# Gate and up of a dense feed-forward: x's high and low parts together past one stationary weight tile, in two halves of a PSUM bank

**Profile.** How to read it: one execution, slowest core, us unless ns; L and a number is a source line. 1 busy time by engine, 2 the same in 40 slices (tenths; PEclk the granted TensorE clock), 3 DMA queues, 4 the chain that set the end, 5 groups by cost and what they waited for, 6 DMA issues and landing times.

```text
span 1805.2 us, 24383 instructions
## 1 busy us (share of the span) xinstructions
PE 1772.5 (98%) x9397; PEld 1514.6 (84%) x9397; DVE 1368.5 (76%) x1282; ACT 1067.9 (59%) x914; POOL 53.4 (3%) x88
## 2 busy tenths in 40 slices
PE   8999999999999999998999999999999999999997
PEld 7998888999999988877888888888888888888885
DVE  7677557554556775676888988988888888888887
ACT  4543444343336434445677777776686776866774
POOL 2000000200000000004000000000000000000100
PEclk9999999999999999998999999999999999999999
DMA  6544445965545454456999999999999999999994
GB/s 219 186 147 159 138 149 187 362 199 187 187 148 180 147 163 129 163 202 226 389 376 381 379 366 393 375 374 385 368 384 382 369 388 376 376 382 365 392 395 152
DMA packets 246811, 506.64 MB, mean 281 GB/s; under 512 B 11344, under 2 KB 64720, under 8 KB 246736
## 3 DMA queue, kind: packets, MB, share of 16 engines
q1 hardware_dynamic: 241376, 486.20, 75.2%
q0 software_dynamic: 4352, 15.74, 2.3%
q10 hardware_dynamic: 1008, 3.67, 0.5%
HBM read 489.85 MB, written 15.73 MB: 280 GB/s over the span
## 4 chain that ended last, share of the span: by engine, by line
PE 89%; ACT 4%; DVE 4%; issue 2%; DMA 1%; POOL 0%; ACTq 0%; SPq 0%; DVEq 0%; POOLq 0%
PE ps L1038 27%; PE ps L1040 27%; PE ps L1039 27%; PE ps L1044 4%; ACT w_hi_new L771 2%; DVE w_lo L1516 1%; PE ps L1400 1%; ACT w_hi L771 1%; PE ps L1266 1%; DVE w_lo L1511 1%; DMA raw<-in_w_mem_kv_dram 0%; PE ps L1217 0%; DMA raw_new<-in_moe_w_down_dram 0%; PE ps L1376 0%; PE ps L1060 0%
## 5 line engine op out<-in xcount | busy, mean ns | idle before, releaser
L771 ACT ACTIVATE w_hi<-raw 128x2048 fp32r<-128x2048 f32 x316 | 589.5, 1896 | 125.1 <-PE ps L1040 80.8
L1516 DVE TENSOR_TENSOR w_lo<-raw,w_hi 128x2048 fp32r<-128x2048 f32 x192 | 433.2, 2286 | 63.7 <-ACT w_hi L771 63.6
L1511 DVE TENSOR_TENSOR w_lo<-raw,w_hi 128x2048 fp32r<-128x2048 f32 x121 | 277.0, 2291 | 176.5 <-ACT w_hi L771 176.1
L1039 PE MATMUL ps<-w_lo,xe_hi 128*128 128x512 f32 x640 | 249.1, 389 | 0.0
L1516 DVE TENSOR_TENSOR w_lo_new<-raw_new,w_hi_new 128x2048 fp32r<-128x2048 f32 x96 | 217.0, 2286 | 29.0 <-ACT w_hi_new L771 29.0
L1038 PE MATMUL ps<-xT_hi,w_hi 128*128 128x256 f32 x736 | 211.6, 288 | 0.0
L1039 PE MATMUL ps<-xT_lo,w_hi 128*128 128x256 f32 x736 | 208.2, 283 | 0.0
L1040 PE MATMUL ps<-xT_hi,w_lo 128*128 128x256 f32 x736 | 208.2, 283 | 0.0
L1038 PE MATMUL ps<-w_hi,xe_hi 128*128 128x512 f32 x480 | 190.7, 397 | 1.6 <-DVE w_lo L1516 1.6
L1040 PE MATMUL ps<-w_hi,xe_lo 128*128 128x512 f32 x480 | 187.2, 390 | 0.0
L771 ACT ACTIVATE w_hi_new<-raw_new 128x2048 fp32r<-128x2048 f32 x96 | 179.7, 1913 | 6.8 <-DMA raw_new<-in_moe_w_down_dram 5.6
(11 more groups left out here) (336 smaller groups left out, 2984.4 us busy)
## 6 DMA issues: line engine op xcount, KB each, us to landing
raw<-in_moe_w_up_dram SPq DMA_DIRECT2D x96, 1024.0 KB, 5.6
raw<-in_moe_w_down_dram SPq DMA_DIRECT2D x80, 1024.0 KB, 5.0
raw<-in_moe_w_gate_dram SPq DMA_DIRECT2D x64, 1024.0 KB, 6.3
raw<-in_w_in_dram SPq DMA_DIRECT2D x62, 1024.0 KB, 5.1
raw_new<-in_moe_w_gate_dram SPq DMA_DIRECT2D x48, 1024.0 KB, 5.1
raw_new<-in_moe_w_down_dram SPq DMA_DIRECT2D x32, 1024.0 KB, 7.3
raw_new<-in_moe_w_up_dram SPq DMA_DIRECT2D x16, 1024.0 KB, 5.9
raw<-in_ffn_w_gate_dram SPq DMA_DIRECT2D x11, 1024.0 KB, 5.2
```

Of the source, the lines that this page charges most:

```text
L771: return eng.activation(dst, src, func, **kw)
L1039: eng.matmul(dst, a[0], b[1], start=False, stop=False)
L1511: tt(lo[c % RAW][:, 0:kt * n_], raw[c % RAW][:, 0:kt * n_], hi[c % HI][:, 0:kt * n_].bitcast(f32), ALU.subtract).then_inc(lo_done, 1)
L1516: tt(lo_moe[m % MRAW][:, :], raw_moe[m % MRAW][:, :], hi_moe[m % MHI][:, :].bitcast(f32), ALU.subtract)\
```

**Starting point.**

- median of 3 runs: 1802.97 us (1802.16 to 1803.7)
- the profiled execution: 1806.97 us
- its span: 1805.2 us
- mean granted TensorE clock: 0.992
- TensorE matmul busy: 1772.5 us (98%)
- VectorE busy: 1368.5 us (76%)
- ScalarE busy: 1067.9 us (59%)
- DMA, mean over the span: 281 GB/s

**Reference program.**

```python
def _swiglu(u, wg, wu, wd):
    return (jax.nn.silu(u @ wg) * (u @ wu)) @ wd
...
        u = _rmsnorm(x, norm_ffn[layer])
        if layer % 2 == 0:
            x = x + _swiglu(u, ffn_w_gate[layer // 2], ffn_w_up[layer // 2], ffn_w_down[layer // 2])
        else:
            x = x + _moe_swiglu(u, moe_router[layer // 2], moe_w_gate[layer // 2], moe_w_up[layer // 2], moe_w_down[layer // 2])
```

**Modification.** The high and low parts of x become two halves of one tensor. In gate and up, the high weight tile meets both parts in one matmul of 512 moving columns, which puts high by high in the first half of a bank and high by low in the second; the low weight tile then adds its 256 columns to the first half. Each column tile takes a bank of its own, so gate has banks 0 and 1 and up has banks 2 and 3. VectorE adds the two halves of each bank as it reads them, the silu works in place on that sum in SBUF, and the product of gate and up reads SBUF.

```diff
-        xthi = at("xT_hi", [P, KT, S], f32r)
-        xtlo = at("xT_lo", [P, KT, S], f32r)
+        xT2 = at("xT_parts", [P, 2, KT, S], f32r)
+        xthi, xtlo = xT2[:, 0, :, :], xT2[:, 1, :, :]
...
@@ ScalarE, gate @@
-                    eng.wait_ge(chunk_used, a["c"] + 1)
-                    if p >= 2:
-                        eng.wait_ge(hid_done, p - 1)
-                    act(sg[:, p % 2, :], ps[:, (2 * p) % 4, :], ACT.Silu).then_inc(silu_done, 1)
+                    eng.wait_ge(gate_sum, p + 1)
+                    act(sg[:, p % 2, :], sg[:, p % 2, :], ACT.Silu).then_inc(silu_done, 1)
...
@@ TensorE @@
+            def mm_parts(bank, a, b2, first, last):
+                eng.matmul(ps[:, bank, :].rearrange("p (b s) -> p b s", b=2), a[0], b2, start=first, stop=False)
+                return eng.matmul(ps[:, bank, 0:S], a[1], b2[:, 0, :], start=False, stop=last)
...
-                    if p >= 2:
-                        eng.wait_ge(silu_done if kind == "gate" else hid_done, p - 1)
-                    b = (2 * p + (kind == "up")) % 4
+                    if p:
+                        eng.wait_ge(gate_sum if kind == "gate" else up_sum, p)
+                    b = 2 * (kind == "up")
                     for f in range(2):
                         for k in range(KT):
                             xt_part(a, f == 0, k)
-                            last = mm3(ps[:, b, f * S:(f + 1) * S], parts(w, slice(None), k, slice(f * P, (f + 1) * P)),
-                                       parts(XT, slice(None), k), k == 0, k == KT - 1)
+                            last = mm_parts(b + f, parts(w, slice(None), k, slice(f * P, (f + 1) * P)), xT2[:, :, k, :],
+                                            k == 0, k == KT - 1)
...
@@ VectorE @@
+            def summed(dst, bank):
+                return eng.tensor_reduce(dst.rearrange("p (f s) -> p f s", f=2),
+                                         ps[:, bank:bank + 2, :].rearrange("p f (b s) -> p f s b", b=2), AX.X, ALU.add)
...
+                elif kind == "gate":
+                    p = a["p"]
+                    eng.wait_ge(chunk_used, a["c"] + 1)
+                    summed(sg[:, p % 2, :], 0).then_inc(gate_sum, 1)
                 elif kind == "up":
                     p = a["p"]
                     eng.wait_ge(chunk_used, a["c"] + 1)
+                    summed(hh[:, p % 2, :], 2).then_inc(up_sum, 1)
+                    eng.wait_ge(up_sum, p + 1)
                     eng.wait_ge(silu_done, p + 1)
-                    tt(hh[:, p % 2, :], ps[:, (2 * p + 1) % 4, :], sg[:, p % 2, :], ALU.mult).then_inc(hid_done, 1)
+                    tt(hh[:, p % 2, :], hh[:, p % 2, :], sg[:, p % 2, :], ALU.mult).then_inc(hid_done, 1)
```

More of the change, by code:

```diff
@@ L446, in hybrid_trunk @@
         row_seq, y_back, route_gates = sem("choice_seq"), sem("y_rows_back"), sem("route_gates")
+        gate_sum, up_sum = sem("gate_summed"), sem("up_summed")
         zero_made, m_comb, m_tab = sem("zero_rows_made"), sem("moe_combined"), sem("moe_tables")
```

**After the run.** Run time stayed within half a per cent, down by 0.19%.

The changed kernel takes 1800.32 us (median of 14 runs, 1797.55 to 1804.34) against 1803.77 us for the kernel before (median of 14, 1801.62 to 1805.99). The ratio is 0.9981, with a 95% interval of 0.9974 to 0.9989: 3.45 us less, between 2.0 and 4.7 us. The profiled execution of the changed kernel took 1799.69 us, with a span of 1797.8 us and a mean granted TensorE clock of 0.994.

The account below looks back on a forecast made before the run. The prediction took TensorE as the dense feed-forward's only limit: 352 removed matmuls at 0.013 us save 4.7 us, the added VectorE sums return nothing as waits, and later work moves up fully, giving 1798.3 us, range 1796.5 to 1801.5 us.

Parts of the forecast that it names:

- That TensorE alone sets the stage: Dense feed-forward, 329 to 520 us: TensorE is the only limit, busy all 191 us; VectorE is busy 96 us, DMA 65%.
- That a removed matmul takes a fixed part of 0.013 us with it, 4.7 us over 352: Gate and up: each triple of 0.36 us becomes a pair of 0.347 us, 352 times, taking 4.7 us off TensorE's path.
- the strongest way to the other side: Gate and up: narrow matmuls behind wide ones lose their 0.12 us spacing, or sums delay splits; 0.02 us per pair, about 1805 us.
- That the sums bring nothing back as a wait: VectorE in the dense feed-forward: 22 sums of 1.2 to 1.4 us, up to 31 us, fit in about 90 us free.
- the place that the forecast had called the tightest: Last down chunk: 5.4 us of matmuls behind up against about 3.5 us for sum, product and both splits, so no wait.
- That the rest moves up by the whole saving: Behind the dense feed-forward, experts included: work bound to chunks used up starts earlier by the whole saving, 4.7 us.

**Why the prediction was right in its direction and its range, and where it was not.**

The forecast was 1798.3 us, in a range of 1796.5 to 1801.5 us, and 0.72 for faster by over 0.2%. The median is 1800.32 us, a gain of 0.19% with an interval of 0.11% to 0.26%. So it lies just within 0.2%, the outcome that had been given 0.24, and 0.72 was too sure. The forecast had also started from 1802.97 us, the median of three runs; from the 1803.77 us of fourteen its own saving would have led to 1799.1 us.

**That TensorE alone sets the stage** was right. From 329 to 520 us it was busy throughout before the change, and after it the stage became 1.6 us shorter, from 186.84 to 185.26 us (1.65 us in a second pair of profiles).

**That a removed matmul takes a fixed part of 0.013 us with it, 4.7 us over 352** had the right direction and a size too large. (352 x 0.013 is 4.6 us; with 0.0133, from 0.12 and 0.2267 us, it is 4.7 us.) Wide matmuls among wide ones take 0.227 us and narrow ones among narrow ones 0.120 us, and the pair was to cost their sum, 0.347 us. In the changed kernel it costs 0.3528 us against 0.3598 us for the triple: 0.0070 us saved, 352 x 0.0070 = 2.5 us. **The main cause of the small outcome is the alternation of one wide and one narrow matmul**, in which a wide one takes 0.236 us. With two wide and then two narrow the same matmuls took 0.3480 us a pair, with eight and eight 0.3483 us, and with the narrow one made wide as well 0.4533 us, which is 2 x 0.2267. Laying x's parts side by side in SBUF changed nothing (0.3528 us). Why single alternation costs this is not shown. It also slows the wide matmuls of down that follow, by 0.27 us in all. The stage gave 3.1 us less than the 4.7 us forecast: 2.2 us in the pairs, 0.3 us in down, and 0.7 us in the waits of the next step. The trace of the kernel before already held the sign, once in each round, where the wide matmuls of down follow the narrow ones of up. These are the first, the sixth and the eleventh of one down chunk:

```profile
385.57 0.40 PE L1038 MATMUL ps<-w_hi,hiddenT_hi 128*128 128x512 f32 x1
...
386.74 0.39 PE L1040 MATMUL ps<-w_hi,hiddenT_lo 128*128 128x512 f32 x1
...
387.87 0.39 PE L1039 MATMUL ps<-w_lo,hiddenT_hi 128*128 128x512 f32 x1
```

The first five take 1.16 us (mean of nine rounds), the next five 1.13 us. The forecast took both spacings from unmixed queues. It named a longer spacing only as the strongest way to the other side, for the narrow matmul and at 0.02 us a pair; it was the wide one, and 0.006 us.

The Trainium skill, "TensorE: Matmul & The Clock Gate", section "Back-to-back issue gap", gives N/2.4 + 2.5 ns as the gap of an isolated matmul of N columns at the full clock. In the full queues of this trace 0.227 and 0.120 us are some 13 ns above 512/2.4 and 256/2.4 ns. By the page's figure, removing a matmul would have been worth an estimated 0.9 us here (352 x 2.5 ns); the measurement decides.

**That the sums bring nothing back as a wait** was wrong, by a little. They cost 1.22 us each, as estimated (1.2 to 1.4 us), and there is room for them. But VectorE works in order, and the sum stands behind a split. In the second round, weight chunks land 12 to 17 us after their issue, while the zero rows for the experts are written in the same stretch; that these delay them is likely but was not tested. The split waits for the late chunk, the sum behind it with it, and TensorE waits for the bank. Before the change a bank came round again only after two rounds, and this lateness stayed hidden; now it comes round after one. The waits are about 0.7 us in the changed kernel's profile. With the old three matmuls put back and the sums kept the stage took 187.89 us, 1.05 us more than before. With the sum placed ahead of the split these waits went, and one of about 0.3 us came up at the last down chunk, the place that the forecast had called the tightest.

**That the rest moves up by the whole saving** was not the whole story. Of the 3.45 us measured, the stage accounts for 1.6 us. Behind it the profile of before took 1289.9 us and that of the changed kernel 1284.7 us (1287.8 and 1283.3 us in second profiles), with code that the change does not touch. Of this a single wait ahead of the first expert's down chunk makes 2.8 us (4.7 against 1.9 us; 4.1 against 1.8 us in the second profiles), and 6.8 us at half clock (1.2 GHz) follow the long form of it. The kernel with two wide and then two narrow matmuls, unchanged between two profiles, showed the wait once at 5.1 and once at 1.8 us, so it is not bound to the change. In most of the long cases GpSimd's third write of dispatched rows had taken 2.6 to 3.0 us in place of 0.96 us. The change may make the short form likelier: none of 50 times of the kernel before comes down to where its short form would be by estimate, at 1799.5 us. That is not shown, and no step of the forecast had it. So that the forecast came so near to the time was luck: what was gained behind the stage made up for a part of what was missing in it.

**What to carry to other kernels.**

Price a matmul from a queue that has the mix of widths it will run in, not from two unmixed ones: here 0.227 + 0.120 us became 0.353 us, and grouping by two brought it to 0.348 us without any other change. When a value that used to be read in place now needs an extra pass on an in-order engine, look at what stands ahead of that pass in its order and at the latest landing of that in the whole stage, not only at the engine's free time. And when a saving of a few microseconds is to be shown, compare the stage itself: here the unchanged part behind it varied by more than the saving.

**What the runs showed of the hardware.**

- A wide matmul (512 columns) among wide ones starts 0.227 us before the next, a narrow one (256) among narrow ones 0.120 us; alternating singly the wide one takes 0.236 us and the narrow one 0.117 us, 0.006 us a pair above the sum. In groups of two the pair is only 0.001 us above it, and in groups of eight 0.002 us, so the price is not a fixed one for each switch. Why was not shown.
- The slower spacing outlasts the narrow matmuls: ten wide ones take 2.324 us from start to start behind single alternation, 2.294 us behind narrow ones alone, and 2.267 us behind wide ones.
- With the two 256-column halves of the moving operand 8 KB apart or side by side, the matmul took the same (0.2360 us in both).
- VectorE's sum of two halves, 1024 values in a partition read from PSUM and 512 written, took 1.22 us; the product of 512 values took 0.69 us both from PSUM and from SBUF.
- A wait of 4.7 us on TensorE was followed by a first matmul of 512 columns at 0.79 us, with a granted clock of 0.85 on average over 23 us; a wait of 1.9 us was followed by one of 0.50 us and a clock of 1.00. Each of the five profiles with a wait of 4.1 to 5.1 us there shows 6.8 us at half clock (1.2 GHz) behind it, and none of the six with a wait of 1.8 to 2.1 us does.
